# Moving twelve matmul groups per stream from behind a convolution into its tap stage

## The edit

Ahead of each token half's taps two groups of the other stream are cut in, in section T, and two more behind the fifth part of each channel group, where one stood before, which makes three. These are twelve groups per stream, and as many fewer are left behind pw2: 54 of 144 and 24 of 96. The order of the groups among themselves, and the steps of the LayerNorm counted from the end of the taps, stay.

```diff
@@ conv_part
     other(lead)
     for o in range(2):
         main.append(("sec", "T"))
+        other(2)
         for g in range(2):
-            for part in range(5):
+            for part in range(len(TAP_PARTS)):
                 main.append(("tap", s, o, g, part))
                 other(gap)
+            other(2)
         main.append(("sec", "D"))
         plan += norm((s, "cn", o), start + len(main) + 1, 1, 1.2 if s == 0 else 1)
         other(span)
```

## The computation

```python
def conformer_conv(h, pw1_w, pw1_b, dw_w, dw_b, cn_g, cn_b, pw2_w, pw2_b):
    a, gte = jnp.split(h @ pw1_w + pw1_b, 2, axis=-1)
    u = a * jax.nn.sigmoid(gte)
    u = lax.conv_general_dilated(u, dw_w[:, None, :].astype(u.dtype), window_strides=(1,),
                                 padding=[(CONV_PAD, CONV_PAD)],
                                 dimension_numbers=('NWC', 'WIO', 'NWC'),
                                 feature_group_count=D_MODEL) + dw_b      # width 31, 1024 channels
    u = jax.nn.silu(layer_norm(u, cn_g, cn_b))
    return u @ pw2_w + pw2_b

def sq_relu_mlp(h, w1, b1, w2, b2):
    return jnp.square(jax.nn.relu(h @ w1 + b1)) @ w2 + b2
...
        yp = post_norm_update(yp, op, g1p, ln1_g[i], ln1_b[i])
        ys = post_norm_update(ys, os_, g1s, ln1_g[i], ln1_b[i])
        yp = post_norm_update(yp, sq_relu_mlp(modulate(yp, sh2p, sc2p), *mw), g2p, ln2_g[i], ln2_b[i])
        ys = post_norm_update(ys, sq_relu_mlp(modulate(ys, sh2s, sc2s), *mw), g2s, ln2_g[i], ln2_b[i])
```

## Where the time went without the edit

| | |
|---|---|
| median of three runs | 1723.01 us |
| the profiled execution: its own time; span of its slowest core | 1729.26 us; 1727.4 us |
| TensorE matmuls, busy | 1544.9 us (89% of the span) |
| VectorE; ScalarE; GpSimd, busy | 696.0 (40%); 781.7 (45%); 311.9 us (18%) |
| chain that ended last, by engine | PE 77%, ACT 7%, DMA 6%, issue 5%, DVE 4% |
| tap matmuls L710, 3,968 of them | 73.5 us busy; idle before them 27.3 us, most of it "issue" |
| bias pass L1046, VectorE | 32 of 744 ns each |
| first-layer eviction L778 and L780, ScalarE | 601 and 540 ns each |

### One profiled run, no edit

The page is one execution under the profiler, slowest core; times in us unless marked ns, Lnnn a source line. Parts: engine busy times, 40 slices in busy tenths (PEclk is TensorE's granted clock), DMA queues, the critical chain, the costliest instruction groups (busy, mean ns, idle before and its releaser), DMA issues.

```text
span 1727.4 us, 33166 instructions; the slowest of 8 cores (1700.4 to 1727.4 us)
## 1 busy us (share of the span) xinstructions
PE 1544.9 (89%) x12360; PEld 756.3 (44%) x12360; DVE 696.0 (40%) x1257; ACT 781.7 (45%) x1281; POOL 311.9 (18%) x478
## 2 busy tenths in 40 slices
PE   0499698799998999999898999999998999999995
PEld 0144334133333554555555556556444444444444
DVE  0036445334443485542151573552041554342217
ACT  0356325544545164713333546732423446742355
POOL 1017533100000153400011032320010124100001
PEclk9899887689999999999999999999999999999998
DMA  9861944033872744955224252342433332564302
GB/s 173 169 219 17 160 79 67 1 50 50 129 109 32 174 68 66 161 99 83 42 50 82 43 94 54 66 81 50 76 68 58 74 73 56 119 139 78 74 1 98
DMA packets 28218, 146.06 MB, mean 85 GB/s; under 512 B 2464, under 2 KB 8096, under 8 KB 13216
## 3 DMA queue, kind: packets, MB, share of 16 engines
q0 software_dynamic: 16416, 116.79, 40.2%
q1 hardware_dynamic: 11648, 27.16, 4.8%
HBM read 250.25 MB, written 10.49 MB: 151 GB/s over the span
## 4 chain that ended last, share of the span: by engine, by line
PE 77%; ACT 7%; DMA 6%; issue 5%; DVE 4%; POOL 1%; ACTq 0%; DVEq 0%; POOLq 0%; SPq 0%
PE ps L655 32%; PE ps L665 21%; PE ps L688 7%; PE ps L710 4%; DMA RING<-W 4%; DMA RP<-xP 2%; PE ps L678 2%; PE ps L611 2%; PE ps L676 2%; PE ps L636 2%; PE ps L592 2%; PE ps L582 2%; ACT ARENA L754 2%; ACT ps L778 1%; PE ps L638 1%
## 5 line engine op out<-in xcount | busy, mean ns | idle before, releaser
L655 PE MATMUL ps<-ARENA,RING 128*128 128x512 bf16 (+2 forms) x2368 | 475.2, 355 | 4.5 <-ACT ARENA L780 1.8
L655 PEld LDWEIGHTS ps<-ARENA,RING 128*128 128x128 bf16 x2368 | 229.2, 98 | 233.9 <-issue 31.5
L665 PE MATMUL ps<-HP,RING 128*128 128x512 bf16 x1024 | 247.5, 392 | 2.7 <-DVE ARENA L967 2.7
L665 PE MATMUL ps<-HS,RING 128*128 128x352 bf16 (+1 forms) x1280 | 236.2, 340 | 6.5 <-ACT ARENA L780 4.3
L1060 POOL DMA_DIRECT2D RING<-W x111 | 60.7, 548 | 971.3 <-PE ps L655 382.7
L778 ACT ACTIVATE ps<-ps,VEC 128x512 f32<-128x512 f32 (+1 forms) x224 | 134.6, 601 | 221.1 <-PE ps L665 219.3
L986 DVE SCALAR_TENSOR_TENSOR ARENA<-ps,COEF,ARENA 128x352 f32<-128x352 f32 (+2 forms) x208 | 128.8, 631 | 237.8 <-PE ps L655 237.4
L986 DVE SCALAR_TENSOR_TENSOR RP<-ps,COEF,RP 128x512 f32<-128x512 f32 x160 | 119.1, 749 | 178.3 <-PE ps L655 178.0
L665 PEld LDWEIGHTS ps<-HS,RING 128*128 128x128 bf16 x1280 | 123.1, 98 | 113.7 <-issue 14.2
L754 ACT ACTIVATE ARENA<-ps 128x1024 bf16<-128x1024 f32 (+1 forms) x132 | 119.4, 905 | 100.2 <-PE ps L611 99.9
L665 PEld LDWEIGHTS ps<-HP,RING 128*128 128x128 bf16 x1024 | 97.0, 100 | 130.9 <-issue 40.6
(11 more groups left out here) (105 smaller groups left out, 1662.1 us busy)
## 6 DMA issues: line engine op xcount, KB each, us to landing
RING<-W POOLq DMA_DIRECT2D x111, 1024.0 KB, 9.1
ARENA<-xS SPq DMA_DIRECT2D x3, 1408.0 KB, 14.3
ARENA<-xS SPq DMA_DIRECT2D x1, 4224.0 KB, 21.4
RP<-xP SPq DMA_DIRECT2D x2, 2048.0 KB, 48.7
yP<-RP SPq DMA_DIRECT2D x8, 512.0 KB, 6.4
ARENA<-xH SPq DMA_DIRECT2D x1, 2048.0 KB, 19.8
yS<-ARENA SPq DMA_DIRECT2D x4, 512.0 KB, 2.8
yS<-ARENA SPq DMA_DIRECT2D x8, 256.0 KB, 2.2
```

The lines of the kernel that those rows point to most:

```text
L655: i = pe.matmul(ps[:, b, 0:tw], slot[:, kc, m % 4 * 128:(m % 4 + 1) * 128], src[:, kc, c0:c0 + tw], start=kc == 0, stop=kc == 7)
L665: i = pe.matmul(ps[:, b, 0:tw], slot[:, kc, m % 4 * 128:(m % 4 + 1) * 128], H[s][:, kc, a0:a0 + tw], start=kc == 0, stop=kc == 7)
```

## A guess before measuring

TensorE was taken to bound the stretch, so only waits could go: about 16 us saved, 2 back, 2 regained and some 5 taken off for the norms, 11 gained. Forecast 1712 us, range 1703 to 1721.

## Timing with the edit

New time over old: 0.9939, so faster.

The kernel after the change took 1713.02 us in the median, the kernel before 1723.12 us beside it: ratio 0.9939, with a 95% interval of 0.9919 to 0.9959.

The account below looks back on a forecast made before the run.

Parts of the forecast that it names:

- The waits: At the convolution taps: 16.3 us of TensorE waits for bias pass and evictions go, less 1 to 2 us for third groups.
- 2 us regained behind the 3.0 us wait: First taps after the 3.0 us eviction wait took 2.79 us against 1.57 elsewhere; a shorter wait may return 2 us.
- 5 us taken off for LayerNorms that come closer together behind the second pointwise matmul: Twelve groups fewer there bring two LayerNorms closer together on VectorE and ScalarE, costing some 5 us.
- Code stalls "stay and may move by a few us": Inside the taps: "issue" stalls stay and may move by a few us.
- weights don't matter: At the moved groups: no weight piece is used twice, and PE showed no wait for one; no size given.
- The sum: Whole change: about 16 us saved, 2 back, 2 regained, some 5 taken off for the norms; 11 gained.
- The way to a slower kernel: Latent stream's remainder, 24 groups, too short to hide its second norm: 19 us lost in both streams, 1731 us; slower 0.05.

## Afterwards

### Why the prediction was right in its total, and where a term was missing

The main cause of the measured gain, 10.1 us at 1723.12 us, is that groups of the other stream now stand where TensorE waited for PSUM banks at the taps: those waits, 16.3 us, went to zero, and some 10 us came back as other idle time. That it is the place and not the move shows from the same twelve groups put elsewhere: between the tap parts the kernel took 1720.4 us and ahead of the convolution 1728.1 us, against 1719.73 before. With only the two groups ahead of the taps it took 1715.4, with only those behind the channel groups 1715.0. The total of the forecast was met in part by luck: its sum was 11 us, and the mean over the cores gained 4 to 5.

- **The waits.** The forecast was that 5.9, 1.7 and 1.2 us of waits for the bias pass and 4.5 and 3.0 us for evictions go, with 1 to 2 us left where the third group behind a channel group waits for an eviction that queues behind the pass. The first part was right: in the trace after, none of the five is left on any of the eight cores. The 1 to 2 us did not come: behind the channel groups no wait for VectorE is left on the slowest core. Waits of the MLP groups for VectorE did rise from 1.1 to 2.4 us, but at other places: 0.3 us at 894 us, ahead of the second half's taps, and 0.3 and 0.8 us at 963 and 971 us, behind them.
- **2 us regained behind the 3.0 us wait.** Right at that place: the first taps took 1.57 us in place of 2.79, and the group behind them, 2.53 us before, took 1.5. But the granted clock fell elsewhere: behind a new 2.59 us stall it was 0.50 and six groups took 10.06 us, where seven groups of this size took 8.52 us at a clock of 1.00.
- **5 us taken off for LayerNorms that come closer together behind the second pointwise matmul.** Right in size, and only in part in place. Waits for the norm's squares rose from 3.3 to 5.6 us, for ScalarE's evictions from 3.9 to 5.0, for VectorE's by the 1.3 above, for GpSimd's copies by 0.4: 5.1 us together. On the slowest core 3.3 us of the rise stand behind the second pointwise matmuls, where the forecast had it; 1.8 stand in the tap sections.
- **Code stalls "stay and may move by a few us".** This is the step that failed: "issue" stood outside the sum. Before the taps it rose from 13.5 to 18.0 us (17.8 in a second trace). The forecast also reasoned that weights don't matter since PE showed no wait for a piece. PE never waits for one; but the extra groups empty a piece earlier, and so one more load, the sixth, starts between tap parts. There PE runs out of instructions: a load at 846.02 us, then stalls of 1.23 and 2.59 us. In that token half "issue" rose by 3.4 us, most of the 4.5. With all six loads held behind the taps, the five of the kernel before among them, and all else as in the change, "issue" fell to 6.2 us and the kernel took 1694.9 us against 1710.9. Much of what that run gained may thus have been there before the change as well; no run held the loads in the kernel before.
- **The sum.** Idle time of PE from the first pointwise matmul of the first convolution to the end, mean of the cores: 44.1 us before, less 16.3 of bank waits, plus 4.5 of code stalls before the taps, 5.1 of the waits above and 0.6 of other "issue", is 38.0; the trace after has 38.1. So 6.0 us of idle time are gone, and the stretch is 4.5 us shorter in the mean of the cores, not 11. The time of 1713.02 us came out beside the 1712 forecast because the slowest core gained more than the mean did. The slowest core lay about 7.5 us above the mean of the cores before (32 executions) and 4 to 5 after (5). In a second comparison the gain was 7.5 us for the slowest core and 5.2 for the mean. Why the cores lie closer together wasn't shown. The profiled pair shows how far cores stray by themselves: 13.2 of its 16.4 us arose ahead of the first convolution, in code that both kernels share, with a granted clock of 0.78 before and 0.91 after between 250 and 420 us.
- **The way to a slower kernel**, 19 us lost because 54 and 24 groups behind the second pointwise matmul hide the norms no longer, did not come. With the twelve groups ahead of the convolution that stretch is as short, and the waits for the norm's squares rose by 2.4 us, not 19. That kernel was 8.4 us slower all the same; ScalarE's evictions ahead of the taps cost 7.7 us there in place of 4.5, and the rest wasn't traced.

The code fetch is visible in the profile as a DMA queue of its own, called "instruction": 1.69 MB in 103 packets of 16.4 KB (`q8 instruction: 103, 1.69, 0.4%` on the profile's page of either kernel). All 56 "issue" stalls of 1 us or longer before the taps of the kernel after end 1.0 to 1.7 us behind the landing of such a packet. The Trainium skill, page "Runtime: NRT & Kernel Launch", section "Instruction fetch mechanics", says that the sequencer fetches the next 16 KiB by a DMA queue of its own while the present one runs, and that the cost is mostly hidden. The packet size agrees; hidden it is not here, where taps of 32x32 use up 96 matmuls and as many weight loads in 1.57 us while a 1 MB weight load moves beside them. How the load delays the code wasn't shown.

### What to carry to other kernels

A wait at a phase boundary is filled with work that needs other banks, and the same work a few steps away fills nothing: ask where it stands, not how much was moved. When work is moved, follow what it releases: earlier use of a weight piece starts the next load earlier, and beside a stretch of many tiny matmuls that load costs code stalls, though no instruction ever waits for the weights. Keep large loads out of such stretches, and judge an 8-core change by the mean over the cores as well as by the slowest.

### What was not expected of the hardware

Six weight loads of 1 MB beside the 32x32 taps cost 11.6 us of "issue" time (17.8 with them, 6.2 without). All idle time of PE fell by 10.2 us when they were held, and the stretch from the first pointwise matmul of the first convolution on by 14.4. A part of the other 4.2 us is the granted clock: on the slowest core it was 0.50, the lower of its two levels (1.2 GHz), in the 5.8 us behind the stalls near 850 us, and 1.00 there when the load was held.
